# Sums of squares in a second PSUM bank and partly on VectorE, and a mask added in bfloat16

### What does this kernel compute?

```python
def rmsnorm(t, g, eps=RMS_EPS):
    tf = t.astype(jnp.float32)
    tf = tf * lax.rsqrt(jnp.mean(tf * tf, axis=-1, keepdims=True) + eps)
    return (tf * g.astype(jnp.float32)).astype(t.dtype)
...
        m = ...mixer(hn, ...)
        h = h + rmsnorm(m, g[1])
        f = sq_relu_mlp(rmsnorm(h, g[2]), mlp_w1[i], mlp_w2[i])
        h = h + rmsnorm(f, g[3])
...
def segsum_exp(a_cum):
    l = a_cum.shape[-1]
    diff = a_cum[..., :, None] - a_cum[..., None, :]
    mask = jnp.tril(jnp.ones((l, l), dtype=bool))
    return jnp.where(mask, jnp.exp(jnp.where(mask, diff, 0.0)), 0.0)
```

### What does the change do?

The sums for the second norm of a pair (the norm of the new `h`, four sites) go to a slot of the accumulator banks, named `var1` to `var4`, in place of bank 6. In the norms that follow a product (seven sites) ScalarE's squares of tiles 0 to 5 are added by VectorE into `rs`, and TensorE sums three tiles: that one, and tiles 6 and 7. In the state-space part the mask is held in bfloat16 and added with one bfloat16 matmul against the bfloat16 identity.

```diff
+        ssd16 = C("ssd_mask").bitcast(BF16)[:, 0:4 * P]
...
-        def sums_pe(L, cnt, done, nt, T, upto):
+        def sums_pe(L, cnt, done, nt, T, upto, name=None):
...
                 if j == 0:
-                    st_open(L, cnt)
+                    if name:
+                        done["bank"] = acc_open(L, cnt, name)
+                    else:
+                        st_open(L, cnt)
+                        done["bank"] = 6
...
+        def tail_pe(L, cnt, done, T, upto):
+
+            while done["j"] < upto:
+                j = done["j"]
+                done["j"] += 1
+                if j == 0:
+                    st_open(L, cnt)
+                L.take("sq" if j else "sqa")
+                src = sq[:, j - 1, :] if j else rs
+                at = blocks(T)
+                for i, (s, n) in enumerate(at):
+                    mm = L.eng.matmul(ps[0:n, 6, 2 * i:2 * i + 2], src[:, s:s + n], ones[:, 0:2],
+                                      start=j == 0 and i == 0, stop=j == 2 and i == len(at) - 1)
+                if j == 2:
+                    L.put(mm, "st_full")
+
+        def square_tile(L, j, src, T, scale=1.0):
+
+            dst = sq[:, j % 2, 0:T] if j else rs[:, 0:T]
+            if j >= 3:
+                L.take("sqd_free")
+            if len(src.shape) == 3:
+                dst = halves(dst, T)
+            L.fin(L.eng.activation(dst, src, ACT.Square, scale=scale), "sqd" if j < 6 else "sq")
+
+        def sum_dve(L, j, T):
+
+            if 1 <= j < 6:
+                L.take("sqd", 2 if j == 1 else 1)
+                ins = L.eng.tensor_tensor(rs[:, 0:T], rs[:, 0:T], sq[:, j % 2, 0:T], ALU.add)
+                L.fin(ins, "sqd_free")
+                if j == 5:
+                    L.tell("sqa")
...
-        def mlp_pe(L, cnt, src, T):
-            rms_pe(L, cnt, DT, T)
+        def mlp_pe(L, cnt, src, T, name):
+            rms_pe(L, cnt, DT, T, name)
             gemm_grid(L, cnt, 8, 32, src, T, src="hn")
             done = {"j": 0}
             gemm_deep(L, cnt, 32, 16, 2, lambda k: big[:, k * T:(k + 1) * T], T, src="hid",
-                      after=lambda m: sums_pe(L, cnt, done, DT, T, m))
-            sums_pe(L, cnt, done, DT, T, DT)
+                      after=lambda m: tail_pe(L, cnt, done, T, m // 6))
+            tail_pe(L, cnt, done, T, 3)
             spread_pe(L, cnt, T)
...
-                pe.matmul(ps[:, r, :], ident, C("ssd_mask"), start=True, stop=False)
+                pe.matmul(ps[:, r, :], eye16, ssd16, start=True, stop=False)
...
         def square_out(L, cnt, m, dst, T):
 
             b = acc_in(L, cnt)
-            square_act(L, m, bank(b, T), T, 1.0 / WSCALE)
+            square_tile(L, m, bank(b, T), T, 1.0 / WSCALE)
...
-            for n in range(7):
-                split_lo(L, dcnt)
+            for m in range(8):
+                if m % 2 == 0:
+                    split_lo(L, dcnt)
+                sum_dve(L, m, T)
+                if m % 2 and m < 7:
+                    split_lo(L, dcnt)
...
-            split_lo(L, dcnt)
+            for m in range(8):
+                sum_dve(L, m, SEQ)
+                if m == 3:
+                    split_lo(L, dcnt)
```

More of the change, by code:

```diff
@@ L522, in rms_act @@
             root_act(L, T)
-        def sums_pe(L, cnt, done, nt, T, upto):
+        def sums_pe(L, cnt, done, nt, T, upto, name=None):
[8 more added lines that the diff above has]
+                        done["bank"] = 6
+                L.take("sq")
+                at = blocks(T)
+                for i, (s, n) in enumerate(at):
+                    mm = L.eng.matmul(ps[0:n, done["bank"], 2 * i:2 * i + 2], sq[:, j % 2, s:s + n], ones[:, 0:2],
+                                      start=j == 0 and i == 0, stop=j == nt - 1 and i == len(at) - 1)
+                if j < nt - 2:
+                    L.put(mm, "sq_free")
+                if j == nt - 1:
+                    L.put(mm, "acc_full" if name else "st_full")
+        def tail_pe(L, cnt, done, T, upto):
             while done["j"] < upto:
@@ L530, in sums_pe @@
                     st_open(L, cnt)
-                L.take("sq")
+                L.take("sq" if j else "sqa")
+                src = sq[:, j - 1, :] if j else rs
                 at = blocks(T)
                 for i, (s, n) in enumerate(at):
[L534 to L538, removed]
-                    L.put(mm, "st_full")
-                    rms_done.append(L.made["st_full"])
+                    mm = L.eng.matmul(ps[0:n, 6, 2 * i:2 * i + 2], src[:, s:s + n], ones[:, 0:2],
+                                      start=j == 0 and i == 0, stop=j == 2 and i == len(at) - 1)
+                if j == 2:
+                    L.put(mm, "st_full")
+        def square_tile(L, j, src, T, scale=1.0):
[12 more added lines that the diff above has]
+                    L.tell("sqa")
         def spread_pe(L, cnt, T):
@@ L551, in spread_pe, with rms_pe @@
             L.put(mm, "st_full")
-        def rms_pe(L, cnt, nt, T):
-            sums_pe(L, cnt, {"j": 0}, nt, T, nt)
+            rms_done.append(L.made["st_full"])
+        def rms_pe(L, cnt, nt, T, name=None):
+            sums_pe(L, cnt, {"j": 0}, nt, T, nt, name)
             spread_pe(L, cnt, T)
@@ L573, in rms_wide, with rms_dve @@
             L.step(L.eng.reciprocal(rs[:, 0:T], rs[:, 0:T]))
-        def rms_dve(L, width, T, eps, keep=False):
+        def rms_dve(L, width, T, eps, keep=False, name=None):
             r = roots(T)
             n, k = r.shape[0], r.shape[1]
-            L.take("st_full")
-            L.fin(L.eng.tensor_scalar(r, ps[0:n, 6, 0:2 * k:2], 1.0 / width, eps, ALU.mult, ALU.add), "st_free")
+            if name:
+                b, free = acc_named(L, name)
+            else:
+                L.take("st_full")
+                b, free = 6, "st_free"
+            L.fin(L.eng.tensor_scalar(r, ps[0:n, b, 0:2 * k:2], 1.0 / width, eps, ALU.mult, ALU.add), free)
             L.tell("var")
@@ L769, in second_pe @@
             pe = L.eng
-            rms_pe(L, cnt, DT, SEQ)
+            rms_pe(L, cnt, DT, SEQ, "var4")
             gemm_grid(L, cnt, 8, 30, n2, SEQ, src="hn")
@@ L933, in second_pe @@
             gemm_deep(L, cnt, 16, 16, 2, lambda k: zt(k), SEQ,
-                      after=lambda m: sums_pe(L, cnt, done, DT, SEQ, m))
+                      after=lambda m: tail_pe(L, cnt, done, SEQ, m // 6))
             L.take("memn", 8)
@@ L938, in key_after @@
                 if m == 0:
-                    sums_pe(L, cnt, done, DT, SEQ, DT)
+                    tail_pe(L, cnt, done, SEQ, 3)
                 if m == 2:
@@ L973, in second_pe @@
             gemm_grid(L, cnt, 8, 8, n2, SEQ, src="memo",
-                      after=lambda m: sums_pe(L, cnt, done3, DT, SEQ, m if m > 2 else 0))
-            sums_pe(L, cnt, done3, DT, SEQ, DT)
+                      after=lambda m: tail_pe(L, cnt, done3, SEQ, m // 6))
+            tail_pe(L, cnt, done3, SEQ, 3)
             spread_pe(L, cnt, SEQ)
@@ L979, in second_pe @@
             gemm_deep(L, cnt, FT2, FT2, 1, lambda k: zt(k), SEQ, src="hid2",
-                      after=lambda m: sums_pe(L, cnt, done4, DT, SEQ, m))
-            sums_pe(L, cnt, done4, DT, SEQ, DT)
+                      after=lambda m: tail_pe(L, cnt, done4, SEQ, m // 6))
+            tail_pe(L, cnt, done4, SEQ, 3)
             spread_pe(L, cnt, SEQ)
@@ L1313, in _ @@
                       order=[4, 5, 6, 7, 0, 1, 2, 3],
-                      after=lambda m: sums_pe(L, cnt, done, DT, T0, m if m > 2 else 0))
-            sums_pe(L, cnt, done, DT, T0, DT)
+                      after=lambda m: tail_pe(L, cnt, done, T0, m // 6))
+            tail_pe(L, cnt, done, T0, 3)
             spread_pe(L, cnt, T0)
-            mlp_pe(L, cnt, n1, T0)
-            rms_pe(L, cnt, DT, T0)
+            mlp_pe(L, cnt, n1, T0, "var1")
+            rms_pe(L, cnt, DT, T0, "var2")
             def rope_after(m):
@@ L1401, in _ @@
             gemm_grid(L, cnt, 8, 8, n2, SEQ, src="hn2",
-                      after=lambda m: sums_pe(L, cnt, done2, DT, SEQ, m if m > 2 else 0))
-            sums_pe(L, cnt, done2, DT, SEQ, DT)
+                      after=lambda m: tail_pe(L, cnt, done2, SEQ, m // 6))
+            tail_pe(L, cnt, done2, SEQ, 3)
             spread_pe(L, cnt, SEQ)
-            mlp_pe(L, cnt, n2, SEQ)
+            mlp_pe(L, cnt, n2, SEQ, "var3")
             second_pe(L, cnt)
@@ L1642, in mt_act @@
                     L.take("hx")
-                    square_act(L, m - 1, h2(m - 1), SEQ)
+                    square_tile(L, m - 1, h2(m - 1), SEQ)
                 if m % per == per - 1 and m < 7:
@@ L1911, in solve, with mlp_dve @@
                 L.step(eng.tensor_tensor(T[0:rows, i + 1:n, 0:i], T[0:rows, i + 1:n, 0:i], t, ALU.add))
-        def mlp_dve(L, hx, nx, T, g):
-            rms_dve(L, D, T, 1e-6, keep=True)
+        def mlp_dve(L, hx, nx, T, g, name):
+            rms_dve(L, D, T, 1e-6, keep=True, name=name)
             scale_low(L, nx, hx, T, lambda j: V("norm_g", g + j))
```

(21 more changed lines are left out.)

### What does the profiler show before the change?

The page is one execution under the profiler, slowest core; times in us unless marked ns, Lnnn a source line. Parts: engine busy times, 40 slices in busy tenths (PEclk is TensorE's granted clock), DMA queues, the critical chain, the costliest instruction groups (busy, mean ns, idle before and its releaser), DMA issues.

```text
span 3099.9 us, 40034 instructions
## 1 busy us (share of the span) xinstructions
PE 2673.2 (86%) x16578; PEld 1760.5 (57%) x16578; DVE 1430.1 (46%) x2218; ACT 958.7 (31%) x1535; POOL 74.4 (2%) x60
## 2 busy tenths in 40 slices
PE   6969979999989896899997996757784988899997
PEld 5758768888778553444444444544443456444443
DVE  4773525541254455265313553454444333387732
ACT  3322222222222443222222332114543234243321
POOL 0620000000000000000000000000000000000000
PEclk9975788999979755899997995758896999899998
DMA  3100001222212100022221210000001223022221
GB/s 136 69 1 28 29 28 71 94 110 82 82 64 82 55 1 1 28 82 109 109 82 55 109 70 27 1 15 1 30 1 55 82 82 109 28 82 109 92 93 46
DMA packets 27732, 188.10 MB, mean 61 GB/s; under 512 B 3072, under 2 KB 3584, under 8 KB 6048
## 3 DMA queue, kind: packets, MB, share of 16 engines
q1 hardware_dynamic: 27072, 183.77, 16.2%
q10 hardware_dynamic: 480, 1.79, 0.2%
HBM read 183.45 MB, written 2.10 MB: 60 GB/s over the span
## 4 chain that ended last, share of the span: by engine, by line
PE 77%; DVE 13%; ACT 5%; issue 2%; DMA 1%; DVEq 0%; ACTq 0%; POOL 0%; SPq 0%; POOLq 0%
PE ps L428 36%; PE ps L425 20%; PE ps L534 4%; PE ps L1002 1%; PE ps L1348 1%; DVE wsp L409 1%; PE ps L549 1%; ACT wsp L398 1%; DVE wk L618 1%; PE ps L990 1%; DVE wk L2436 1%; PE ps L1370 1%; PE ps L839 1%; DMA raw_w<-slabs 1%; DVE h L621 1%
## 5 line engine op out<-in xcount | busy, mean ns | idle before, releaser
L428 PE MATMUL ps<-hn,wsp 128*128 128x512 f16 x3120 | 693.8, 386 | 28.9 <-DVEq L226 10.3
L409 DVE SCALAR_TENSOR_TENSOR wsp<-raw_w,wsp 128x2048 f16<-128x2048 f32 (+1 forms) x176 | 389.4, 2213 | 473.2 <-ACT wsp L398 462.5
L428 PEld LDWEIGHTS ps<-hn,wsp 128*128 128x128 f16 x3120 | 309.1, 99 | 410.5 <-issue 35.0
L428 PE MATMUL ps<-big,wsp 128*128 128x512 f16 (+2 forms) x2304 | 469.1, 365 | 5.0 <-DVE wk L2064 2.8
L425 PE MATMUL ps<-hn,wsp 128*128 128x264 f16 x3552 | 414.6, 280 | 13.3 <-DVE hn L378 7.8
L425 PEld LDWEIGHTS ps<-hn,wsp 128*128 128x128 f16 x3552 | 352.4, 99 | 74.3 <-issue 14.4
L398 ACT ACTIVATE wsp<-raw_w 128x2048 f16<-128x2048 f32 (+1 forms) x176 | 325.0, 1846 | 168.1 <-PE ps L425 66.4
L428 PEld LDWEIGHTS ps<-big,wsp 128*128 128x128 f16 (+1 forms) x2304 | 231.7, 101 | 232.6 <-issue 6.4
L534 PE MATMUL ps<-cst,wk 128*128 128x2 f32 (+1 forms) x1064 | 155.4, 279 | 101.4 <-DVEq L226 46.7
L425 PE MATMUL ps<-big,wsp 128*128 128x264 f16 x1920 | 220.8, 278 | 0.1
L534 PEld LDWEIGHTS ps<-cst,wk 128*128 128x128 f32 (+1 forms) x1064 | 155.1, 241 | 112.0 <-DVEq L226 47.5
(11 more groups left out here) (349 smaller groups left out, 2704.2 us busy)
## 6 DMA issues: line engine op xcount, KB each, us to landing
raw_w<-slabs SPq DMA_DIRECT2D x166, 1024.0 KB, 5.2
raw_w<-slabs SPq DMA_DIRECT2D x8, 384.0 KB, 5.2
h<-xin SPq DMA_DIRECT2D x1, 2112.0 KB, 8.1
out<-hn SPq DMA_DIRECT2D x8, 256.0 KB, 2.8
big<-memx ACTq DMA_DIRECT2D x1, 1024.0 KB, 4.9
cst<-consts SPq DMA_DIRECT2D x1, 995.5 KB, 9.6
sml<-small SPq DMA_DIRECT2D x1, 768.0 KB, 11.7
wk<-ropes ACTq DMA_DIRECT2D x1, 528.0 KB, 3.6
```

The source lines that it names most:

```text
L409: L.fin(L.eng.scalar_tensor_tensor(wsp[:, n % NW, 1, lo:hi], raw_w[:, q % 2, 0:hi - lo], WSCALE, wsp[:, n % NW, 0, lo:hi], ALU.mult, ALU.s ...
L428: return L.eng.matmul(ps[:rows, b, 0:T], lhsT, rhs, start=start, stop=stop)
```

### How long did it take before?

| what | before |
|---|---|
| time, median of 3 runs (lowest, highest) | 3124.55 us (3105.73, 3124.89) |
| time of the profiled execution | 3101.67 us |
| its span | 3099.9 us |
| TensorE (PE) busy | 2673.2 us, 86% |
| VectorE (DVE) busy | 1430.1 us, 46% |
| ScalarE (ACT) busy | 958.7 us, 31% |
| L534 PE, the sums of squares, 1064 records | 155.4 us busy, 101.4 us idle before |
| L409 DVE, the weights' low parts, 176 | 389.4 us busy |
| share of the chain that ended last: PE / DVE / ACT | 77% / 13% / 5% |

### Did it help?

Run time went down by 2.6%.

The changed kernel takes 3040.75 us (median of 4 runs, 3028.14 to 3045.90) where the kernel before takes 3124.48 us: a ratio of 0.9736, with a 95% interval of 0.9707 to 0.9765. That is 2.6% faster.

A forecast was written before the change was run, and what follows sets the result against it. TensorE was taken to bound the kernel where the change acts. Gains of 37 (second norms), 31 (tails) and 14 us (mask) made 82 us; about 10 us were taken off, giving 3052 us, range 3018 to 3086.

The forecast's parts named there:

- Second norms: At four sites, sums of squares in their own bank run beside the adds and end about 9 us earlier: about 37 us.
- Tails: Behind seven products, five tiles fewer summed on TensorE save 4.65 us at two sites, 4.35 us at five: about 31 us.
- Mask: In the state-space part, one bfloat16 pass saves 1.5 us sixteen times, 24 us, of which 14 us were counted.
- Ten us taken off for the memory attention's wait for weights: The memory-attention stage waits for split weights and would swallow about 10 us of what comes before it.
- The strongest way to the other side: VectorE's adds, waiting for squares, delay weight splits; seven tails start next weights some 11 us later, time about 3130 us.

### Why was the prediction right, and where its terms were wrong?

The forecast was 72 us faster, 3052 us; the kernel takes 3040.75 us, 83.7 us less than before, and between the two profiled executions it is 73.5 us. The main cause has two parts: the sums of the second norms no longer wait for the last scaled tile (35.9 us in the traces), and behind seven products TensorE stops for the sums of three tiles in place of eight (48.1 us; the mean of four traces with the shorter tails lies 48.3 us below that of three without them). With only the tails shortened the kernel took 3058.26 us and with only the extra bank 3079.93 us, beside 3123.51 us. A third part worked against them: the bfloat16 mask cost 10.6 us. The mechanism of the two gains was as forecast, but that the total came so near was luck: three errors in the terms cancelled.

- **Second norms, forecast 37 us: right.** The step was that the sums, as long as before, would start with the first square and end some 9 us earlier at each of four sites. The sums still take 14.2 us for 96 matmuls, begin 0.15 us behind the first square, and the four stretches fell from 113.7 to 77.8 us; with only the extra bank to 78.6 us. Every trace with that bank has 77.6 to 78.6 us, every one without it 112.0 to 114.2 us.

- **Tails (the sums behind a product), forecast 31 us: the right mechanism, too small a size.** The step multiplied the matmuls saved by their own time, 4.65 us at each of two sites of 528 tokens and 4.35 us at each of five of 512, and put the waits around them at nothing. Most sites agree: 5.5 and 4.7 us behind the two MLPs, 4.4 and 3.3 us behind two other products (the 8.0 us of the recurrent stretch cannot be told from its differences of clock). The two last do not: 8.5 us behind the memory attention and 13.7 us behind the feed-forward part. There ScalarE squared a tile only behind the eviction of the next one, so TensorE waited about 1.54 us ahead of the sums after each block, which the page showed only within the idle total of all sums. The sums' own busy time fell by 5.1 and 5.6 us, somewhat more than forecast; the waits fell with it, from 6.2 to 4.0 us and from 10.8 to 4.0 us, and these 2.1 and 6.7 us the forecast did not have. The rest is not placed. With only ScalarE's order changed, and every sum still on TensorE, the two stretches gave 8.4 and 12.0 us and the kernel took 3103.92 us beside 3125.53 us: removing the waits alone is worth nearly what the change gained there.

- **Mask, forecast a gain of 14 us: the wrong sign.** The step took the time saved in one group of heads and multiplied it by sixteen, at a clock taken as given. A group did become 1.3 us shorter at the lower clock level. But the mean granted clock of the part fell from 0.65 to 0.51, and the part grew from 157.1 to 167.7 us. With only the mask's product changed it was 167.7 us at 0.51 too, and the kernel took 3130.79 us beside 3125.53 us; with the float32 mask put back into the whole change the part had 157.8 us at 0.65 and the kernel 3021.15 us. So the float32 product kept the clock up. That it did so by its amount of work is supported, not shown: with four bfloat16 products in place of one the clock was 0.60 and the part 165.8 us, in one trace. The Trainium skill, in "TensorE: Matmul & The Clock Gate", Part 1, says that the clock is set by how busy the engine has been recently, the throttled level being the default that activity releases. The traces agree in direction, 0.51 with the light product and 0.65 with the heavy one.

- **Ten us taken off for the memory attention's wait for weights: not there.** The tails ahead of that stretch and inside it kept their 3.3 and 8.5 us to the end, and TensorE's idle time in the stretch fell, from 32.0 us (216.00 less 183.96) to 30.1 us (207.46 less 177.41).

- **The strongest way to the other side, late weight splits at the seven tails: did not come.** Behind each of the four second norms the next product began 2.74 to 2.79 us behind the spread of the norm, released by the normalized tile and not by a weight, in the kernel after as in the kernel before. The 35 adds, 24.4 us of VectorE, lay beside TensorE's blocks but for the last one at the tails of the memory attention and the feed-forward part: there TensorE waited 2.48 and 2.49 us for it, which the forecast had at nothing.

By the traces the sum is 35.9 + 48.1 - 10.6 = 73.4 us, where the forecast had 37 + 31 + 14 - 10 = 72. The tails' 17 us more and the 10 us that were not lost made up for 25 us on the mask.

### What carries over to other kernels?

Count a small operation in a product's stream by the step from block to block, its wait included, not by its own busy time: in the last product here 2.57 us a block (16.85 us from block to block, less 14.28 us for its 66 matmuls) for sums counted at 0.87 us, and 1.80 us of it went by reordering another engine. Give back-to-back norms separate accumulators, so that the second's sums run beside the first's application. Before making one TensorE operation lighter in a stage with idle time, read the granted clock there: a gain worked out at one level can be lost by falling to the other.

### What did the runs show of the hardware that was not expected?

A lighter product on TensorE made a stage slower. In the state-space part sixteen float32 products of 128x512 went with a mean granted clock of 0.65 in the kernel before and three of the runs (154.7 to 157.8 us), sixteen bfloat16 ones with 0.51 (167.7 us, twice), and sixty-four bfloat16 ones with 0.60 (165.8 us). The float32 part itself is not fixed: in the run that changed only ScalarE's order at the end it took 162.5 us, at 0.62. TensorE was busy for about three quarters of the part with either product (117.3 of 157.1 us, 125.9 of 167.7 us), so the busy time does not tell them apart, and what in the product moves the clock stays open.

Short waits can cost more than their length. Behind the memory attention in the kernel before, of three blocks of 24 matmuls behind waits of 1.54 us two took 7.03 us, at a granted clock of 0.76, and one 5.34 us, at 1.00; without the waits all three took 5.34 us. In the last product five of the six blocks of 66 behind such waits took 14.4 us, as without waits, and one 15.7 us. The Trainium skill, in "TensorE: Matmul & The Clock Gate", section "A second HAM failure mode", tells of a kernel whose short idle times between groups of matmuls made the clock swing. The short blocks here agree with that, the long ones hardly.

The same code of the recurrent layer took 421.7, 430.5, 437.7 and 438.4 us in four executions, with mean granted clocks of 0.77, 0.76, 0.74 and 0.74, and with the shorter tail 413.7, 430.1, 431.1 and 431.5 us, with 0.78, 0.73, 0.73 and 0.74. That alone moves a profile by up to 17 us, so a gain in one stretch counts only where several traces show it.
